# Contracting the sample rows over 128 instead of 64 in a hybrid attention and retention layer

### What does this kernel compute?

```python
def _fox_sample(q, k, v, logf, cache_k, cache_v, cache_logf):
    ...                       # v_all: 256 cached rows and 64 new ones
    p = jax.nn.softmax(s, axis=-1)
    return jnp.einsum('bhqk,bkhd->bqhd', p.astype(v.dtype), v_all)

def _ret_chunk(state, qc, kc, vc, lg):     # l = 64 sample tokens
    ...
    s = jnp.einsum('bnhk,bmhk->bhnm', qf, kf) * decay[None]
    o = jnp.einsum('bhnm,bmhv->bnhv', s, vf) + jnp.einsum('bnhk,hn,bhkv->bnhv', qf, q_dec, state)
    new_state = jnp.exp(lg * l)[None, :, None, None] * state + jnp.einsum('bmhk,hm,bmhv->bhkv', kf, k_dec, vf)
    return new_state, o
```

### Which lines change?

The 64-row operands get 128 rows, of which the upper 64 are zero, and both matmuls contract over 128. `kds`, `v_s` and the last tile of `ps_t` are zeroed in rows 64 to 127 once, by VectorE, GpSimd and VectorE; the last tile of `hf` has zeros there already, since its input is padded.

```diff
-    place("kd", [P, TILES, P]); place("kds", [DEC, P + HR * OWN_S])
+    place("kd", [P, TILES, P]); place("kds", [P, P + HR * OWN_S])
...
-    place("c_s", [P, SKEYS], F32R); place("v_s", [DEC, D]); place("o_fox", [P, DC, M])
+    place("c_s", [P, SKEYS], F32R); place("v_s", [P, D]); place("o_fox", [P, DC, M])
...
+        pool.wait_ge(fox_zeroed, 4)
+        nc.gpsimd.memset(mem["v_s"][DEC:P, :], 0.0).then_inc(v_s_zeroed, 1)
         pool.wait_ge(logf_ready, 1)
...
+            if p == 0:
+                pool.wait_ge(v_s_zeroed, 1)
...
         dve.wait_ge(c_done, 3)
-        nc.vector.tensor_scalar(mem["kds"][:, 0:P], bank(6, P)[0:DEC], mem["kd_cols"][0:DEC, TILES:TILES + 1], None, ALU.mult)\
+        nc.vector.memset(mem["kds"][DEC:P, :], 0.0)
+        nc.vector.tensor_scalar(mem["kds"][0:DEC, 0:P], bank(6, P)[0:DEC], mem["kd_cols"][0:DEC, TILES:TILES + 1], None, ALU.mult)\
...
         dve.wait_ge(p_moved, 4 * PAIRS + 1)
+        nc.vector.memset(mem["ps_t"][DEC:P, 2, :], 0.0)
         nc.vector.tensor_copy(mem["ps_t"][:, 0:2, :], bank(2, 2 * P).rearrange("p (t n) -> p t n", n=P))
...
-            mm(bank(2 + f % 2, P + HR * OWN_S, P), mem["hf"][0:DEC, f % 2, TILES, :], mem["kds"][:], start=True, stop=True)\
+            mm(bank(2 + f % 2, P + HR * OWN_S, P), mem["hf"][:, f % 2, TILES, :], mem["kds"][:], start=True, stop=True)\
                 .then_inc(kdh_done, 1)
...
+        pe.wait_ge(v_s_zeroed, 1)
         pe.wait_ge(ps_copied, 1)
...
-            last = mm(bank(p // 4, P, (p % 4) * P), mem["v_s"][:, pair], mem["ps_t"][0:DEC, 2, :], start=False, stop=True)
+            last = mm(bank(p // 4, P, (p % 4) * P), mem["v_s"][:, pair], mem["ps_t"][:, 2, :], start=False, stop=True)
```

More of the change, by code:

```diff
@@ L232, in build @@
                                                            sem("h_split_pool"), sem("own_ready"))
+    v_s_zeroed = sem("v_s_zeroed")
     cs_loaded, q_prods, q_rotated, qd_ready = sem("cs_loaded"), sem("q_prods"), sem("q_rotated"), sem("qd_ready")
@@ L771, in weigh @@
             dve.wait_ge(c_done, use + 1)
-            nc.vector.tensor_tensor(mem["kds"][:, P + OWN_S * i:P + OWN_S * (i + 1)], bank(6 + use % 2, OWN_S)[0:DEC],
+            nc.vector.tensor_tensor(mem["kds"][0:DEC, P + OWN_S * i:P + OWN_S * (i + 1)], bank(6 + use % 2, OWN_S)[0:DEC],
                                     mem["tab_s"][:, i, :], ALU.mult).then_inc(c_taken, 1)
@@ L916, in values_lo @@
             dve.wait_ge(v_moved, 3 * p + 3)
-            nc.vector.tensor_copy(mem["v_s"][:, p * P:(p + 1) * P], bank(2, P)[0:DEC]).then_inc(v_split, 1)
+            nc.vector.tensor_copy(mem["v_s"][0:DEC, p * P:(p + 1) * P], bank(2, P)[0:DEC]).then_inc(v_split, 1)
         keys_lo(0)
```

### What did one profiled run look like?

The page is one execution under the profiler, slowest core; times in us unless marked ns, Lnnn a source line. Parts: engine busy times, 40 slices in busy tenths (PEclk is TensorE's granted clock), DMA queues, the critical chain, the costliest instruction groups (busy, mean ns, idle before and its releaser), DMA issues.

```text
span 841.1 us, 12835 instructions; the slowest of 8 cores (834.2 to 841.1 us)
## 1 busy us (share of the span) xinstructions
PE 792.1 (94%) x5542; PEld 764.3 (91%) x5542; DVE 301.4 (36%) x607; ACT 223.2 (27%) x402; POOL 76.9 (9%) x83
## 2 busy tenths in 40 slices
PE   1779999997999999999999999999999998999995
PEld 1679999997888999999999999999999898999995
DVE  0597342235542123117454554553632031111001
ACT  3642011102121035216434433432433002111001
POOL 2031342320000001001000000000000000000000
PEclk9899999999999999999999999999999998999999
DMA  8773112046220378880110110110136685888882
GB/s 257 264 233 105 47 55 71 26 127 232 83 83 11 104 241 269 287 281 30 55 37 19 56 56 2 55 55 1 55 110 212 216 268 189 258 286 281 278 277 100
DMA packets 34728, 119.34 MB, mean 142 GB/s; under 512 B 4256, under 2 KB 6368, under 8 KB 34672
## 3 DMA queue, kind: packets, MB, share of 16 engines
q1 hardware_dynamic: 32112, 110.57, 40.2%
q0 software_dynamic: 1840, 5.70, 2.2%
q10 hardware_dynamic: 720, 2.25, 0.8%
HBM read 115.84 MB, written 2.66 MB: 141 GB/s over the span
## 4 chain that ended last, share of the span: by engine, by line
PE 87%; DVE 6%; DMA 3%; ACT 2%; issue 1%; SPq 0%; DVEq 0%; ACTq 0%
PE psum L1029 34%; PE psum L1047 33%; PE psum L1160 5%; PE psum L1281 2%; DMA x<-in_x_t 2%; PE psum L1119 2%; PE psum L1152 2%; DVE x L712 2%; PE psum L1270 2%; DMA ring<-in_w_ret 1%; PE psum L1263 1%; PE psum L1238 1%; PE psum L1218 1%; DVE rs L683 1%; PE psum L1260 1%; PE psum L1180 1%
## 5 line engine op out<-in xcount | busy, mean ns | idle before, releaser
L1047 PE MATMUL psum<-h,w_hi 128*128 128x384 f32 (+1 forms) x1152 | 282.3, 329 | 2.3 <-DVE k_st L906 1.7
L1047 PEld LDWEIGHTS psum<-h,w_hi 128*128 128x128 f32 x1152 | 202.5, 188 | 4.4 <-issue 4.2
L1047 PE MATMUL psum<-h,w_lo 128*128 128x384 f32 (+1 forms) x576 | 188.4, 327 | 0.0
L1029 PE MATMUL psum<-h_own,ring 128*128 128x136 f32 x768 | 99.3, 292 | 20.0 <-DVE h_own L689 10.1
L1029 PEld LDWEIGHTS psum<-h_own,ring 128*128 128x128 f32 x768 | 96.9, 201 | 22.4 <-issue 15.9
L1047 PEld LDWEIGHTS psum<-h,w_lo 128*128 128x128 f32 x576 | 108.2, 188 | 0.0
L1029 PE MATMUL psum<-h,ring 128*128 128x136 f32 x512 | 62.5, 287 | 3.3 <-DVE h L999 3.3
L1029 PEld LDWEIGHTS psum<-h,ring 128*128 128x128 f32 x512 | 62.3, 198 | 3.5 <-issue 3.5
L1029 PE MATMUL psum<-u,ring 128*128 128x136 f32 x512 | 60.5, 279 | 0.0
L1029 PEld LDWEIGHTS psum<-u,ring 128*128 128x128 f32 x512 | 59.8, 190 | 0.0
L424 ACT ACTIVATE w_hi<-ring 128x1024 fp32r<-128x1024 f32 x25 | 26.5, 1060 | 88.8 <-PE psum L1047 64.0
(11 more groups left out here) (213 smaller groups left out, 970.1 us busy)
## 6 DMA issues: line engine op xcount, KB each, us to landing
ring<-in_w_common SPq DMA_DIRECT2D x125, 512.0 KB, 4.7
ring<-in_w_ret SPq DMA_DIRECT2D x68, 512.0 KB, 5.1
hf<-in_x_rows SPq DMA_DIRECT2D x8, 576.0 KB, 4.2
x<-in_x_t ACTq DMA_DIRECT2D x4, 544.0 KB, 16.5
x<-in_x_t SPq DMA_DIRECT2D x4, 544.0 KB, 18.8
table<-in_table POOLq DMA_DIRECT2D x4, 512.0 KB, 3.6
out_v<-v_t SPq DMA_DIRECT2D x8, 96.0 KB, 1.7
out_k<-k_own POOLq DMA_DIRECT2D x2, 384.0 KB, 5.1
```

The costliest lines, as they stand in the source:

```text
L1029: last = mm(out, w[:, c * P:(c + 1) * P], rhs(c), start=start and c == 0, stop=stop and c == DC - 1)
L1047: last = mm(out, a[:, c, 0:rows], mem["h"][:, b, c, t0:t0 + w], start=(c == 0 and m == 0), stop=(c == DC - 1 and m == 2))
```

### What were the times without the change?

| | |
|---|---|
| median of 3 runs | 849.17 us (848.41 to 870.46) |
| span of the profiled execution, slowest core | 841.1 us (cores 834.2 to 841.1) |
| own device time of the profiled execution | not listed |
| TensorE busy | 792.1 us, 94% |
| weight load busy | 764.3 us, 91% |
| VectorE busy | 301.4 us, 36% |
| ScalarE busy | 223.2 us, 27% |
| GpSimd busy | 76.9 us, 9% |
| chain that ended last, by engine | TensorE 87%, VectorE 6%, DMA 3%, ScalarE 2%, issue 1% |
| mean granted clock, core 5 | 0.985 |

### Did it help?

Change in run time: -1.0%.

| | before | after |
|---|---|---|
| median of the runs of this comparison | 848.79 us (844.48 to 870.46, 4 runs) | 839.33 us (838.11 to 851.59, 4 runs) |
| ratio, 95% interval | | 0.9898 [0.9862, 0.9933], or 8.7 us [5.7, 11.7] less |
| profiled execution: own time, span | not listed, 841.1 us | 838.51 us, 836.7 us |
| mean span of the 8 cores | 837.8 us | 833.0 us |
| TensorE busy | 792.1 us | 786.3 us |

The account below looks back on a forecast made before the run. The prediction took TensorE as the bound (94% busy) and summed 2.9 us in the sample attention and 2.2 us in the chunks to 5.1 us. From 849.2 us that gave 844.1 us, 8 times in 10 between 841.8 and 847.0.

Parts of the forecast that it names:

- The bound on TensorE: Whole kernel: span 94% TensorE busy, last-ending wait chain 87% TensorE; both changed groups stand on it, so savings reach the end.
- the size of the pause: Row-count changes: 0.36 us per sample-attention cycle, 2.9 us in eight; 0.27 us per chunk, 2.2 us in eight.
- the forecast 0.18: Chunks: two 64-row records of 160 columns take 0.47 us, would take 0.29 at plain pace; 0.18 us saved per chunk.
- The other forecast term: Chunks: first record behind the 64-row ones holds its successor up 0.33 us, later ones 0.24; 0.09 us saved per chunk.
- the starting point: Whole kernel: time before the change taken as 849.2 us, from which 5.1 us were subtracted.
- The rival: Both groups: pause belongs to change of output region and operand; nothing saved, memset and wait added, 849.5 us; no chance given.
- the doubt: Chunks: part of the pause at the turn from f32 to rounded operands may stay; then 847 us.
- the memset ahead of the probabilities' copy: VectorE, sample attention: claimed harmless, since the copy ends at 656.23 us, 3 us before TensorE comes to it.
- the memset ahead of `kds`: Added memset ahead of `kds`: may hold a weight split up by 0.1 to 0.2 us.

### Why the prediction had the cause right and the size wrong

**The cause of the outcome.** TensorE pauses for 0.39 us in all when it goes from matmuls over 128 rows to one over 64 rows and back. The kernel did that 16 times: once in each of the eight chunks of `hf`, and once for each of the eight head pairs of the sample attention. In these stretches nothing else held the end: 16 x 0.39 = 6.2 us. With every operand at 128 rows there is no such border. The stage of the chunks became 64.33 - 61.20 = 3.13 us shorter, and the stage from the sample attention's value product to the first sum of squares behind it 31.53 - 28.42 = 3.11 us (averages of the eight cores). That it is the border and not the 64-row matmul is shown for the sample attention: with the operands left at 64 rows but its eight 64-row matmuls run in one block, its stage fell from 31.53 to 28.80 us, which is seven of eight pauses. That the added memsets and wait play no part is shown too: with them alone the time ratio was 1.0001 [0.9968, 1.0034] and both stages took 64.33 and 31.53 us.

The Trainium skill, page "TensorEngine Tiling (Array Packing)", section "Key Properties", says that changing the tiling mode drains TensorE, and its section "Available Configurations" lists 64 rows as a mode of its own. The traces agree in that a pause goes with the change of row count; here going there and back took 0.39 us.

**The bound on TensorE.** The prediction said that both stretches lie on TensorE's chain and that the gain reaches the end. It does: the stages behind kept their length within their scatter. With only the sample attention at 128 rows the median fell by 3.7 us, with only the chunks by 3.3 us; the mean span of the eight cores fell by 3.1 and 3.4 us, and with both by 6.4 us.

**The first step that failed, the size of the pause.** The prediction summed 5.1 us, where the two stages measured 6.2 us. Each f32 matmul is two records in the trace. The prediction took 0.117 us per record from a stretch of sixteen that itself ends at a border, so part of a pause (1.87 - 1.79 = 0.08 us) was counted as pace. In the changed kernel the pace is 0.112 us. In the sample attention this made 0.36 us out of 0.39, or 2.9 us out of 3.1.

In the chunks it made 0.27 us out of 0.38 to 0.39, or 2.2 us out of 3.1. The 0.08 us at the entry was left out, and the two 64-row records gave back 0.47 - 0.16 = 0.31 us rather than the forecast 0.18. The other forecast term, 0.09 us for a longer gap behind the first scores record (the first `s_hi` record of the chunk), gave nothing: that gap was 0.33 us before and 0.34 after. It is no pause, since in the changed kernel the two short records and the first scores record together take 0.50 us up to the next one, which is plain pace (2 x 0.14 + 0.23).

**The second step that failed, the starting point: most of the miss.** The forecast of 844.1 us lies 4.8 us above the measured 839.33. The pause makes 1.1 us of that, the starting point 3.5. The prediction took its 5.1 us off 849.2 us, the median of three runs (848.41, 849.17 and 870.46 us). In a later set of 30 runs of the same kernel, the 25 within 1.5% of the fastest have a median of 845.64 us, from 843.58 to 854.62. From there, 845.64 - 6.24 = 839.4 us, and 839.33 and, in a repeat, 839.64 were measured. From 849.17 the right pause would have given 842.9 us, inside the range and still 3.6 us above the measured time. So the range of 841.8 to 847.0 us was too narrow for a starting value out of three runs. The page of before had put that value in doubt already: its span of 841.1 us lies 8.1 us below it, while in the changed kernel's profiled execution the device time is 1.8 us above the span (838.51 against 836.7), and 1.8 to 2.4 us in all the later runs that were not disturbed.

**What stays open.** The first comparison's 8.7 us are best read as 6.2 us of pauses and 2.5 us that belong to long runs of the kernel before; no run isolates the 2.5 us. The repeat (6.0 us between medians) supports this, but the intervals, 5.7 to 11.7 and 4.4 to 9.7 us, hold both figures, and only the stages in the traces tell them apart. Long runs are not spread evenly over the kernels. Of the runs within 1.5% of their fastest, 3 us or more above their own median lie 14 of 37 of the kernel before and 4 of 12 with the added work alone, but none of 7 of the changed kernel and 3 of 32 of the three kernels with part of the borders gone. In most of the long runs one core is several us longer than all others. Whether the change makes such runs rarer, or chance does, isn't shown; none of them has a trace.

**The rival and the doubt.** The prediction's rival was that the pause belongs to the change of output region and operand, and that nothing is saved. The changed kernel changes both as often and has no pause, so it falls. The doubt was that part of the pause in the chunks belongs to the turn from f32 to rounded operands and stays. With the chunks alone at 128 rows their stage fell to 61.25 us, the full 3.1 us, so it falls too.

**The added work.** As forecast, the memset ahead of the probabilities' copy (0.17 us) was free: the copy ended 3 us before TensorE read it. The 0.1 to 0.2 us that the prediction feared from the memset ahead of `kds`, by holding up the split of a weight, can be neither seen nor shut out: the stage it lies in differs by 3 us from core to core. Averaged over the cores that stage took 101.67 us before, 102.97 with the added work alone, and 104.10 in a kernel without any added work.

### What carries over to other kernels?

Where a short contraction stands between full ones on a busy TensorE, compare the distance of starts across the border with the plain pace: here, padding it to the full 128 rows with zeros that are written once cost no TensorE time and took away 0.39 us per trip there and back. Running the short ones in one block took away nearly as much (2.73 of 3.11 us), but as it was written here it changed an output. Take the plain pace from a stretch that touches no border at either end. For a gain below one per cent, read stage lengths on all cores, let the forecast start from a wider set of runs than three, and doubt a starting time that lies far above the profiled span.

### What did the runs show of the hardware?

The f32 matmuls of 128 columns ran at one record per 0.112 us with 64 rows (inside a block of them) as with 128, at a granted clock of 1.00 (2.4 GHz) in these stretches. Weight loads of 64 rows took 184 ns against 192 ns by the records, and this brought nothing.

What surprised was how the records part the pause: in the sample attention 0.20 us up to the first 64-row record (0.64 against 0.44 us) and 0.19 us behind it (0.42 against 0.23), in the chunks 0.08 and 0.31 us. Only the sum over a whole cycle, 0.39 and 0.38 us, is the same, and only it should be read.

The weight loads show what is lost at a border. Timeline of weight loads (PEld), sample attention, first the kernel before, then the changed one:

```profile
660.45 0.52 PEld L1340 LDWEIGHTS psum<-ps_t,ring 128*128 128x128 f32 x4
661.09 0.29 PEld L1343 LDWEIGHTS psum<-ps_t,v_s 64*128 64x128 f32 x2
661.51 0.52 PEld L1340 LDWEIGHTS psum<-ps_t,ring 128*128 128x128 f32 x4
...
660.40 0.30 PEld L1351 LDWEIGHTS psum<-ps_t,v_s 128*128 128x128 f32 x2
660.63 0.53 PEld L1348 LDWEIGHTS psum<-ps_t,ring 128*128 128x128 f32 x4
```

In the changed kernel the load starts 0.11 us before its matmul (660.40 against 660.51, 660.63 against 660.74). In the kernel before, the first load behind each border starts together with its matmul (660.45, 661.09 and 661.51 us in both timelines). So at a border the load no longer runs ahead of the matmul. What inside the engine holds it back, no run here shows.
